# A scan without rows of zeros, and norms between the additions of the last MLP group, in a two-layer diffusion backbone

**Trace summary.** One profiled execution on the slowest core, in us unless ns is written; L12 is line 12 of the kernel. 1 busy time (PEld: TensorE's weight loads), 2 busy tenths in 40 slices (PEclk: granted clock), 3 DMA queues, 4 the chain that ended last, 5 costly groups with the idle time before them and its releaser, 6 DMA issues. The chain is left out here.

```text
span 3438.0 us, 47644 instructions
## 1 busy us (share of the span) xinstructions
PE 3262.4 (95%) x18352; PEld 2877.7 (84%) x18352; DVE 1955.7 (57%) x3355; ACT 998.7 (29%) x2033; POOL 528.9 (15%) x544
## 2 busy tenths in 40 slices
PE   6999999988889999999999799999998999999997
PEld 5665665656679999999999688888898999999996
DVE  5995551347767645544554676664466455445546
ACT  3213442435555321121112242222243211211121
POOL 0010100004344210111011003332232101110110
PEclk7999999999989999999999899999999999999999
DMA  6571111115163111111111212222241111111111
GB/s 262 223 275 42 37 52 41 46 57 133 45 246 116 47 45 42 37 49 43 43 37 49 80 34 69 59 66 68 73 151 37 44 43 37 49 43 43 37 49 55
DMA packets 143093, 257.94 MB, mean 75 GB/s; under 512 B 19580, under 2 KB 116068, under 8 KB 137180
## 3 DMA queue, kind: packets, MB, share of 16 engines
q1 hardware_dynamic: 142940, 255.86, 22.2%
HBM read 231.67 MB, written 24.15 MB: 74 GB/s over the span
## 5 line engine op out<-in xcount | busy, mean ns | idle before, releaser
L1889 PE MATMUL PS<-AHL,WH 128*128 128x384 f32 x3072 | 780.8, 335 | 6.0 <-DVE WL L2232 6.0
L1889 PE MATMUL PS<-Y,WH 128*128 128x384 f32 x3072 | 781.9, 335 | 3.1 <-issue 3.1
L2252 DVE SCALAR_TENSOR_TENSOR XT<-PS,MOD,XT 128x384 f32<-128x384 f32 (+2 forms) x1024 | 495.1, 514 | 220.7 <-PE PS L1889 220.2
L1889 PEld LDWEIGHTS PS<-AHL,WH 128*128 128x128 f32 x3072 | 555.3, 188 | 6.6 <-DVE WL L2232 6.6
L1889 PEld LDWEIGHTS PS<-Y,WH 128*128 128x128 f32 x3072 | 555.8, 188 | 4.5 <-issue 4.2
L1889 PE MATMUL PS<-Y,WL 128*128 128x384 f32 x1536 | 514.0, 335 | 0.0
L1889 PE MATMUL PS<-AHL,WL 128*128 128x384 f32 x1536 | 513.8, 335 | 0.0
L2239 DVE TENSOR_TENSOR AHL<-SQ,AHL 128x384 fp32r<-128x384 f32 x192 | 157.5, 820 | 430.4 <-ACT AHL L1991 430.4
L2166 POOL TENSOR_TENSOR SQ<-RT 128x384 f32<-128x384 f32 x192 | 179.8, 936 | 1321.5 <-ACT RT L1986 1302.1
L1980 ACT ACTIVATE WH<-WU 128x1024 fp32r<-128x1024 f32 x128 | 135.5, 1059 | 730.2 <-DMA WU<-in_wff 730.2
L609 PE MATMUL PS<-HT,WR 128*128 128x384 f32 x960 | 322.3, 493 | 14.9 <-PEq L532 10.3
(11 more groups left out here) (359 smaller groups left out, 4470.8 us busy)
## 6 DMA issues: line engine op xcount, KB each, us to landing
WU<-in_wff SPq DMA_DIRECT2D x128, 512.0 KB, 3.6
XT<-in_wmod SPq DMA_DIRECT2D x13, 2048.0 KB, 9.1
F<-in_wmod SPq DMA_DIRECT2D x9, 2048.0 KB, 8.9
OWR<-in_wslots SPq DMA_DIRECT2D x24, 768.0 KB, 4.4
WR<-in_wslots SPq DMA_DIRECT2D x8, 2048.0 KB, 7.9
PW<-in_wslots SPq DMA_DIRECT2D x24, 512.0 KB, 4.5
OWOR<-in_wslots SPq DMA_DIRECT2D x24, 512.0 KB, 3.6
EB<-cum_rows SPq DMA_DIRECT2D x36, 256.0 KB, 4.3
```

The source lines that it names most:

```text
L1889: mm = nc.tensor.matmul(out, wt(w), x, start=(n == 0 and i == 0), stop=(n == len(terms) - 1 and i == 2))
L2252: ins = nc.vector.scalar_tensor_tensor(out=x, in0=PS[:, 3 + j % 4, a - c * TC:e - c * TC], scalar=MOD[:, l, 40 + b, cond:cond + 1], in1=x, ...
```

**Old kernel.**

- median of three runs: 3438.36 us (3437.58 to 3438.84)
- profiled execution: its own time: 3439.73 us
- profiled execution: its span: 3438.0 us
- TensorE busy in the span: 95%
- VectorE busy: 57%
- ScalarE busy: 29%
- GpSimd busy: 15%
- scan: about 790 to 945 us
- last addition of the first layer's MLP: 1940.90 us
- last addition of the second layer's MLP: 3401.09 us

**Computes.**

```python
def rmsnorm(x, g):
    y = x * lax.rsqrt(jnp.mean(x * x, axis=-1, keepdims=True) + RMS_EPS)
    return y * g

# even layer, one direction of the scan, chunks of 128 tokens
def step(h, inp):
    xc, dtc, Bc, Cc = inp
    cum = jnp.cumsum(dtc * A, axis=1)
    ...
    y = jnp.einsum('bijgr,bjgrp->bigrp', wts, xc)                      # within the chunk
    y = y + jnp.einsum('bign,bgrpn->bigrp', Cc, h) * jnp.exp(cum)[..., None]   # from the state
    h = h * jnp.exp(cum[:, -1])[..., None, None] + jnp.einsum('bjgn,bjgr,bjgrp->bgrpn', Bc, w_end, xc)
    return h, y
# both layers: x = x + gate * mixer(modulate(x)); x = x + gate2 * (square(relu(modulate(x) @ w1)) @ w2)
# at the end: y = rmsnorm(x, norm_f)
```

**Change tried.** In the scan the two zero matmuls that open a tile's banks and the two that close them are left out; the first and last real matmul of each bank carry the start and stop flags. `output` comes before `inter` of the next step instead of behind it. In the last MLP group the 24 `down` tiles go chunk by chunk instead of block by block; ScalarE squares each finished tile, TensorE sums the squares of chunks 0 and 1 between its tiles, and VectorE makes their means and reciprocals between its additions. The last two low-half weight splits move between the additions of the group before. After layer 0 the odd layer begins with the scaling of chunk 0 and only makes the norm of chunk 2 itself. After layer 1 chunks 0 and 1 are scaled by GpSimd and ScalarE, chunk 2 by VectorE, all in place, and y is stored by chunk.

```diff
 # scan, TensorE
-                        for bank in range(2):
-                            nc.tensor.matmul(PS[:, bank, :], ZROW[0:1, 0:P], ZROW[0:1, 0:512], start=True, stop=False)
...
-                                              xs_of(t)[:, h * SP:(h + 1) * SP], EXS[n % 3][:, h, :], start=False,
-                                              stop=False)
-                    if d == 1:
-                        mm = nc.tensor.matmul(PS[:, half, :], ZROW[0:1, 0:P], ZROW[0:1, 0:512], start=False, stop=True)
+                                              xs_of(t)[:, h * SP:(h + 1) * SP], EXS[n % 3][:, h, :], start=(d == 0 and q % 4 == 0),
+                                              stop=(d == 1 and q % 4 == 3))
 # scan, VectorE
                 for n in range(NS):
+                    if n % 2 == 0 and n >= 2:
+                        output(n // 2 - 1, n + 1)
                     if n + 1 < NS:
                         inter(n + 1)
-                    if n % 2 == 0 and n >= 2:
-                        output(n // 2 - 1, n + 2 if n + 1 < NS else NS)
-                    if n + 1 < NS:
                         weights(n + 1)
 # last MLP group
+            def down_tile(g, j):
+                return (j % KD, j // KD) if g == NG - 1 else (j // NC, j % NC)
 # TensorE
+                    def tail_sums(c):
+                        ...
+                        for k in range(KD):
+                            pe.wait_ge(squares_ready.sem, squares_ready.at(NW + KD * c + k + 1))
+                            mm = nc.tensor.matmul(PS[:, c, 0:TC], ones, SQT[:, KD * c + k, :], start=(k == 0), stop=(k == KD - 1))
+                        mm.then_inc(squares_summed.sem, 1)
...
+                            if g == NG - 1 and j in (11, 19):
+                                tail_sums(j // KD - 1)
...
                     down(NG - 1, 0, 4)
+                    if l == 1:
+                        tail_sums(2)
 # ScalarE
+                    for j in range(2 * KD):
+                        tail_square(j)
+                    tail_root(0)
+                    if l == 1:
+                        for k in range(KD):
+                            tail_square(2 * KD + k)
+                            y_gain(0, k)
+                    tail_root(1)
+                    if l == 1:
+                        for k in range(4):
+                            y_gain(1, k)
+                        tail_root(2)
+                        for k in range(4, KD):
+                            y_gain(1, k)
 # GpSimd
+                    if l == 1:
+                        for c in range(2):
+                            pool.wait_ge(rms_ready.sem, rms_ready.at(NC + c + 1))
+                            for k in range(KD):
+                                x = xk[:, k, c * TC:(c + 1) * TC]
+                                nc.gpsimd.tensor_tensor(x, x, RB[:, c * TC:(c + 1) * TC], ALU.mult).then_inc(rows_scaled.sem, 1)
 # VectorE, in sums
+                            if g == NG - 2 and j in (9, 12):
+                                unit(j // 3 - 1, NG - 1, 0, j // 3 - 1)
+                            if g == NG - 1 and j in (13, 22):
+                                tail_mean(j // 9 - 1)
...
-                    unit(2, NG - 1, 0, 2)
-                    unit(3, NG - 1, 0, 3)
                     sums(NG - 1, 0)
+                    if l == 1:
+                        tail_mean(2)
+                        ...   # 8 products of chunk 2 with gain and root
 # SyncE
+                    if l == 1:
+                        for c, e, n in ((0, y_ready, KD), (1, y_ready, 2 * KD), (2, last_scaled, KD)):
+                            sp.wait_ge(e.sem, e.at(n))
+                            sp.dma_start(yT[:, :, c * TC:(c + 1) * TC], xk[:, :, c * TC:(c + 1) * TC]).then_inc(stored.sem, 16)
 # odd layer, VectorE (ScalarE in the same order)
+                chunk(0)
+                part(0)
+                part(1)
                 for z in (GH_, GL_):
...
-                part(0)
-                mean(0)
-                for x in range(1, 4):
-                    part(x)
-                chunk(0)
-                mean(1)
+                part(2)
+                part(3)
                 chunk(1)
-                mean(2)
+                mean()
                 chunk(2)
 # end
-        norm(1, 2, yo, SQF, SM[:, 0:T], 0, final=True)
```

More of the change, by code:

```diff
@@ L227, in hybrid_step @@
         squared, hidden_hi, hidden_split = count("squared"), count("hidden_hi"), count("hidden_split")
-        shifted, high_ready, low_ready = count("shifted"), count("high_ready"), count("low_ready")
+        high_ready, low_ready = count("high_ready"), count("low_ready")
         tile_done = count("tile_done")
@@ L303, in hybrid_step @@
         yna_stored, skip_stored, skip_in = memory_loaded, loaded, [inter_spread[3], spilled, conv_done]
-        skips_scaled, rows_taken, rows_split, zeros_ready = last_gated, gates_zero, gates_split, gates_high
+        skips_scaled, rows_taken, rows_split = last_gated, gates_zero, gates_split
         exponents_made = exponents_masked
@@ L309, in hybrid_step @@
         out_used = cb_done
+        rows_scaled, y_ready, last_scaled = probs_ready, probs_scaled, probs_turned
         dve_own = Chain(count("dve_own").sem)
@@ L430, in in_columns @@
             return a[:, CTX:T].rearrange("p (j r c) -> p j r c", j=8, r=16)[:, :, r0:r1, :]
[L432 to L451, removed]
         def norm_root(act, c, RB):
@@ L455, in norm_root @@
             act.activation(RB[:, c * TC:(c + 1) * TC], RB[:, c * TC:(c + 1) * TC], ACT.Sqrt).then_inc(rms_ready.sem, 1)
[L457 to L518, removed]
@@ L1428, in hybrid_step @@
             e.close(n)
-        ZROW = at_word("zero_row", 39424, [P, 512], F32R)
         steps = [(0, 0), (1, 0)] + [x for t in range(8) for x in ((0, 1 + t), (1, 8 - t))]
@@ L1565, in chunk @@
                         mm = nc.tensor.matmul(PS[64 * e:64 * e + 64, half, q % 4 * P:(q % 4 + 1) * P],
-                                              xs_of(t)[:, h * SP:(h + 1) * SP], EXS[n % 3][:, h, :], start=False,
-                                              stop=False)
-                    if d == 1:
-                        mm = nc.tensor.matmul(PS[:, half, :], ZROW[0:1, 0:P], ZROW[0:1, 0:512], start=False, stop=True)
+                                              xs_of(t)[:, h * SP:(h + 1) * SP], EXS[n % 3][:, h, :], start=(d == 0 and q % 4 == 0),
+                                              stop=(d == 1 and q % 4 == 3))
                     if half == 1:
                         mm.then_inc(chunk_summed.sem, 1)
-                pe.wait_ge(zeros_ready.sem, zeros_ready.at(1))
                 for b in range(4):
@@ L1644, in inter @@
                     dve.wait_ge(inter_scaled.sem, inter_scaled.at(n + 1))
+                    if n >= 3:
+                        dve.wait_ge(step_taken.sem, step_taken.at((n - 1) // 2))
                     y = y_of_tile(steps[n][1])
@@ L1660, in output @@
                                             .rearrange("p (q i) -> p q i", q=8), ALU.add).then_inc(step_taken.sem, 1)
-                nc.vector.memset(ZROW[0:1, 0:512].bitcast(F32), 0.0).then_inc(zeros_ready.sem, 1)
                 weights(0)
@@ L1678, in hybrid_step @@
         exponents_made.close(4 * NS)
-        zeros_ready.close(1)
         for n in range(3):
@@ L1728, in out_and_mlp @@
                        (2, 4): (16, 18), (2, 5): (18, 20), (2, 6): (20, 22), (2, 7): (22, 24)}
+            SQT = at_word(f"tail_squares{l}", 9216, [P, 16, TC]) if l == 0 else at_word("tail_squares1", 9216, [P, 24, TC])
             nops = [(c, k, a, e, cond) for c in range(NC) for k in range(KD) for a, e, cond, tc in SEGS if tc == c]
@@ L1749, in at @@
                 return i * (2 * per_step) + c.at(per_step * g + n)
+            TAIL = 2 if l == 0 else 3
+            def down_tile(g, j):
+                return (j % KD, j // KD) if g == NG - 1 else (j // NC, j % NC)
             def adds_before(n):
@@ L1832, in _ @@
                         unit(4 * NG - 2 + m, 2 + m)
+                    if l == 1:
+                        for c, e, n in ((0, y_ready, KD), (1, y_ready, 2 * KD), (2, last_scaled, KD)):
+                            sp.wait_ge(e.sem, e.at(n))
+                            sp.dma_start(yT[:, :, c * TC:(c + 1) * TC], xk[:, :, c * TC:(c + 1) * TC]).then_inc(stored.sem, 16)
+                        sp.wait_ge(stored.sem, stored.at(48))
                 @block.tensor
@@ L1908, in up @@
                                 square_sums(2)
+                    def tail_sums(c):
+                        if c == 0:
+                            pe.wait_ge(up_taken.sem, at(up_taken, 6, NG - 1, 0, 6))
+                        for k in range(KD):
+                            pe.wait_ge(squares_ready.sem, squares_ready.at(NW + KD * c + k + 1))
+                            mm = nc.tensor.matmul(PS[:, c, 0:TC], ones, SQT[:, KD * c + k, :], start=(k == 0), stop=(k == KD - 1))
```

(100 more changed lines are left out.)

**Forecast.** TensorE was taken to bound the middle of the two MLPs, which the change leaves alone, with VectorE the scan's other limit. 10 + 12 + 13 = 35 us off 3438.4 us gives 3403.5 us; likeliest 3404, range 3390 to 3418 us.

**Outcome.** New time over old: 0.9893, so faster.

The kernel after took 3404.66 us (median of four runs, 3399.2 to 3406.75) against 3438.6 us before (median of four): a ratio on record of 0.9893, 95% interval 0.9879 to 0.9907, so about 37 us less, between 32 and 42. The two medians lie 33.9 us apart and the spans of the two profiled executions 35.3 us; both are inside that interval. The profiled execution took 3404.53 us and spans 3402.7 us. TensorE's busy share stays at 95%, VectorE's at 57%.

What follows compares the result with a forecast made beforehand.

Steps and rivals of the forecast that it cites:

- The scan: Scan: moving the output addition earlier and dropping four row-of-zero matmuls per tile gives about 10 us over eight tiles.
- the share of them that a tile gives back: Scan: of VectorE's 3.21 us wait for a state read, about 1.2 us is regained in each of eight tiles.
- The stop that was feared: Scan: the moved output addition stops VectorE 7.5 us in each of eight tiles, 60 us, giving 3473 us; slower 0.02.
- The rows of zeros: Scan: the four row-of-zero matmuls per tile go too, counted within the 10 us.
- The last MLP group: Both layers: hiding most of 6.0 us of weight waits is offset by added sums and delayed additions, zero net.
- sixteen short sums: Last MLP group: sixteen sums per layer enter TensorE's stream, counted within zero net.
- Between the layers: From the last addition to the third chunk's mean: 47.4 us falls to about 35 us, 12 us less.
- At the end: From the last addition to the span's end: about 14 plus 10 us, 24 us instead of 37, 13 us less.
- Both norm places together: The norms between the layers and at the end: 12 and 13 us less, 25 us.

**Why the total was right and its terms were not.**

The forecast was 35 us less, 3404 us (its terms give 3403.4, where it has 3403.5); measured were about 37 us less, 3404.7 us. That they agree is luck: two terms were far too small, the scan's gain and the last MLP group's loss, and they cancelled.

**Main cause.** The order of VectorE's instructions in the scan. With the output addition moved ahead of the next step's scale and add, and the rows of zeros and the norms left as they were, the kernel took 0.55% less (0.38 to 0.71), 19 of the 37 us. Before, TensorE could not start a tile's chunk sums until VectorE had taken the tile ahead of it, and VectorE did that only behind work for the next step; then VectorE had to wait, since the next product with the state (the state read) stood behind those sums in TensorE's order. Each engine stood still in turn: between the first and the last output addition VectorE waited 22.3 us for TensorE before the change and 1.6 us after it, and a tile takes 14.1 us instead of 16.7 us.

**The scan: 10 us forecast, 21 us measured.** With the new norms in both kernels, the scan's two edits take the ratio to the kernel before from 0.9955 to 0.9893, which is 21 us; in the profiled executions the scan's last output addition came 24 us earlier. The mechanism was right, and so was the bound, VectorE's waits for the state read. The step that failed is the share of them that a tile gives back, put at 1.2 us. The trace had waits of 1.67 us in most tiles and 3.21 us in the one shown, and one of 5.9 us ahead of the last output addition: 22.3 us over eight tiles, 2.8 us for each, of which 2.6 us went. The stop that was feared, 7.5 us in each tile ahead of the moved output addition, did not come: VectorE waits there once, 1.2 us.

**The rows of zeros.** The forecast had them in the same 10 us without a price of their own. Left out alone they gave 0.07%, with an interval that includes zero: TensorE's wait for the output addition grew from 14.2 to 19.7 us instead.

**The last MLP group: zero net forecast, 18.5 us lost.** The stages of the profiled executions that hold the two MLPs became 8.8 us (layer 0) and 9.7 us (layer 1) longer. This is the plain miss: the "sixteen short sums" that enter TensorE's stream in each layer were given no price beside the 6.0 us of waits for weight splits. At the rate of the MLP's own matmuls, six in 1.04 us, sixteen would be 2.8 us a layer, about what the splits give back; but these are of full float32, each leaves two records, and a chunk's eight took 5.32 us. An addition behind such a sum waits 5.59 us for its tile where 0.42 us is usual, so two chunks a layer lengthen TensorE's stream by 2 x (5.59 - 0.42) = 10.3 us, the mean and reciprocal ahead of the last addition hold it up by about 2.5 us, and the weight splits moved away give about 3 us back: 9.8 us a layer, an estimate from these rows, against 8.8 and 9.7. With the squares and the ones in the MLP's rounded type, in which a product leaves one record, 14.9 us of the 18.5 came back. The trace of the kernel before already showed a chunk's sum at 5.44 us, in the norm at its end.

**Between the layers: 12 us forecast, 14.7 us measured**, from the last addition to the third chunk's mean (47.4 to 32.7 us). The two first chunks' means and reciprocals were made ahead of the last addition, as said, and the first chunk was scaled at once. The size was a little low.

**At the end: 13 us forecast, 15.2 us measured** (36.9 to 21.7 us). The third chunk's products were done 13.4 us behind the last addition, 14 were forecast; the root did wait for gains of the second chunk on ScalarE, about 0.7 us. From the last product to the end it is 8.3 us, where 10 us were counted for two stores close together.

Both norm places together: 15 and 15 us gained, 18.5 us paid, 11.4 us net in the profiled execution and, with the new norms beside the old scan, 15.5 us (11 to 20) in the timed runs, where the forecast had 25 us. What stays open is the difference of some 3 to 4 us between stages of profiled executions and timed medians; the scan with the same code took 173.5 us in one execution and 170.0 in another from its first weights to its last output, so differences of this size are not read.

**What to carry to other kernels.**

Where two engines both show waits in one loop, each released by the other, look for one instruction that stands behind work which nobody is waiting for, and count as the most that its move can give the idle time of the busier engine inside the loop, summed over all passes and without the waits ahead of it: here 22.3 us, of which 20.7 went. Leaving out work of the engine that waited made its wait longer here (14.2 to 19.7 us) and the kernel hardly faster. When work moves into the stream of the engine that bounds a stage, price it by its own rows, of the same type and count: the same shape in another number type cost 3.4 times as much here.

**What the runs showed of the hardware that was not expected.**

Eight float32 products of 128x384 with a matrix of ones took 5.32 us in sixteen records, two for each; in the rounded type the same eight took 1.55 us in eight. The Trainium skill, page "FP8 and Floating Point Precision", section "TensorE Precision Notes", says that true float32 takes four passes through the array; here the sum took 3.4 times as long as in the rounded type, and the gap that it made in VectorE's additions, less the usual 0.42 us, 5.17 / 1.39 = 3.7 times, both a little short of four.

VectorE's operations with two operands in the core's memory stretched where GpSimd ran. In the kernel with the output addition moved alone, the add of the state's part (two such operands) took 2.90 us beside a GpSimd multiply that began 0.08 us earlier, and 1.23 us in the kernel after where GpSimd was done; operations that read PSUM stayed at 1.21 us. Timeline of that kernel, VectorE and then GpSimd:

```profile
862.90 1.21 DVE L1640 TENSOR_TENSOR EB<-EB,PS 128x1024 f32<-128x1024 f32 x1
864.14 2.90 DVE L1648 TENSOR_TENSOR yl<-yl,EB 128x1024 f32<-128x1024 f32 x1
```

```profile
862.20 1.90 POOL L1494 TENSOR_TENSOR HS<-HS,SM 128x1024 f32<-128x1024 f32 x1 [3.78 <-PE PS L1529]
864.06 1.90 POOL L1501 TENSOR_TENSOR XW<-xs_a,SM 128x1024 f32<-128x1024 f32 x1
```

The Trainium skill, page "GPSIMD Engine Reference", section "1. Specifications", names this contention for VectorE instructions with two such inputs, and the trace agrees. Where VectorE's add began first it was GpSimd's multiply that stretched: in the kernel after, one that began 0.11 us behind the add (809.42 and 809.31) took 2.88 us, not 1.90, and the add 1.23 us. Over the scan the add was busy for 35.9 us in the kernel with the output addition moved alone, against 27.8 us in the kernel after. The scaling of the weights was 3.4 us shorter in the former (50.2 against 53.6 us), so that VectorE was 4.7 us busier with the two, which goes with its longer tile, 14.9 us against 14.1 us; that the meeting with GpSimd causes the difference was not tested.
